# The front of a decoder layer, by quarters of the channels instead of halves

**Trace summary.** The page is one execution under the profiler, slowest core; times in us unless marked ns, Lnnn a source line. Parts: engine busy times, 40 slices in busy tenths (PEclk is TensorE's granted clock), DMA queues, the critical chain, the costliest instruction groups (busy, mean ns, idle before and its releaser), DMA issues. The chain is left out here.

```text
span 806.2 us, 16042 instructions; the slowest of 8 cores (795.3 to 806.2 us)
## 1 busy us (share of the span) xinstructions
PE 717.3 (89%) x6483; PEld 644.6 (80%) x6483; DVE 340.2 (42%) x771; ACT 369.0 (46%) x738; POOL 249.9 (31%) x168
## 2 busy tenths in 40 slices
PE   0588889999999979999898979999989998869798
PEld 0256778699899979988787879989879887759797
DVE  0249468000011144457867421333343343525574
ACT  1236647221112555544454435666655656425551
POOL 0303562211111731343655322232322313420233
PEclk9999999999999989999999999999999999989899
DMA  8954351382125665743335136545455456786871
GB/s 251 292 148 133 101 148 47 123 291 82 64 74 160 203 193 167 219 119 97 103 90 134 47 92 173 130 133 148 142 162 142 136 145 213 226 270 181 247 272 54
DMA packets 102481, 124.00 MB, mean 154 GB/s; under 512 B 27000, under 2 KB 76472, under 8 KB 102152
## 3 DMA queue, kind: packets, MB, share of 16 engines
q1 hardware_dynamic: 101832, 122.84, 51.1%
q10 hardware_dynamic: 576, 0.14, 0.1%
HBM read 98.47 MB, written 24.48 MB: 153 GB/s over the span
## 5 line engine op out<-in xcount | busy, mean ns | idle before, releaser
L1651 PE MATMUL attention_u<-h_hi,w_hi 128*128 128x264 f32 (+3 forms) x416 | 132.5, 318 | 11.6 <-POOL w_lo L2104 8.9
L1652 PE MATMUL attention_u<-h_lo,w_hi 128*128 128x264 f32 (+3 forms) x416 | 127.0, 305 | 0.0
L1653 PE MATMUL attention_u<-h_hi,w_lo 128*128 128x264 f32 (+3 forms) x416 | 126.6, 304 | 0.0
L2104 POOL TENSOR_TENSOR w_lo<-w_raw,w_hi 128x1024 fp32r<-128x1024 f32 x28 | 66.9, 2394 | 153.6 <-ACT w_hi L1820 153.6
L1651 PEld LDWEIGHTS attention_u<-h_hi,w_hi 128*128 128x128 f32 x416 | 81.2, 195 | 25.7 <-issue 17.5
L855 PE MATMUL hgrn_u<-h_hi,w_hi 128*128 128x344 f32 (+3 forms) x288 | 95.9, 333 | 0.0
L856 PE MATMUL hgrn_u<-h_lo,w_hi 128*128 128x344 f32 (+3 forms) x288 | 87.8, 305 | 0.2 <-issue 0.2
L857 PE MATMUL hgrn_u<-h_hi,w_lo 128*128 128x344 f32 (+3 forms) x288 | 87.7, 304 | 0.0
L1653 PEld LDWEIGHTS attention_u<-h_hi,w_lo 128*128 128x128 f32 x416 | 81.6, 196 | 0.0
L1652 PEld LDWEIGHTS attention_u<-h_lo,w_hi 128*128 128x128 f32 x416 | 81.4, 196 | 0.0
L420 PE MATMUL project_acc<-h_hi,w_hi 128*128 128x416 f32 (+2 forms) x224 | 74.5, 333 | 0.0
(11 more groups left out here) (271 smaller groups left out, 1540.3 us busy)
## 6 DMA issues: line engine op xcount, KB each, us to landing
w_raw<-in_w_qkv SPq DMA_DIRECT2D x36, 512.0 KB, 4.6
project_x<-in_xT SPq DMA_DIRECT2D x8, 1032.0 KB, 7.9
project_before_h<-in_w_ada SPq DMA_DIRECT2D x4, 2048.0 KB, 17.9
w_raw<-in_w_g SPq DMA_DIRECT2D x16, 512.0 KB, 5.1
w_raw<-in_w_b SPq DMA_DIRECT2D x12, 512.0 KB, 4.3
scratch_i_rows<-project_parts SPq DMA_DIRECT2D x16, 256.0 KB, 2.9
project_w_gate<-in_w_ada SPq DMA_DIRECT2D x2, 2048.0 KB, 13.3
hgrn_past_v<-scratch_i_rows SPq DMA_DIRECT2D x16, 256.0 KB, 3.5
```

What stands on the lines that cost most here:

```text
L1651: pe.matmul(to, w_hi[b][:, k, :], h_hi[:, k, c], start=(k == 0), stop=False)
L1652: pe.matmul(to, w_hi[b][:, k, :], h_lo[:, k, c], start=False, stop=False)
L1653: mm = pe.matmul(to, w_lo[b][:, k, :], h_hi[:, k, c], start=False, stop=(k == KD - 1))
L2104: pool.tensor_tensor(w_lo[b][:, :, :], w_raw[b][:, :, :], w_hi[b][:, :, :].bitcast(F32), ALU.subtract).then_inc(s["w_lo_done"], 1)
```

**Starting point.**

| | us |
|---|---|
| time, median of 3 | 807.61 (807.36 to 807.61) |
| the profiled execution's own time | 808.0 |
| its span, slowest core (core 3) | 806.2 |
| spans of all cores | 795.3 to 806.2 |
| TensorE busy | 717.3 (89%) |
| VectorE / ScalarE / GpSimd busy | 340.2 / 369.0 / 249.9 |
| TensorE, first 43.2 us: busy | 12.0 |
| TensorE, 43 to 200 us: all waits for h_lo | 11.2 in 3 waits |
| DMA bytes of a core, first 70 us | 15.00 MB |

**Computes.**

```python
shift, scale, gate = jnp.split(jax.nn.silu(c) @ w_ada + b_ada, 3, axis=-1)
h = rmsnorm(x, norm_gain) * (1 + scale[:, None]) + shift[:, None]
...
qa, ka, va, za, qb, fb, ib, zb, ga, gb = jnp.split(h @ w_in, cuts, axis=-1)
...
# attention branch, HGRN2 branch, gates, output projection
```

**Modification.** The channels of the front come in four quarters of two groups. A quarter's w_ada is two loads of 1 MB, two groups' shift and two groups' scale (256 columns of each row, 1 KB in one piece, where a part had 512 columns, 2 KB). A quarter of the values' weights is 0.5 MB. The loads alternate: x slice 0, values 0, w_ada 0, values 1, w_ada 1, x slice 1, and so on; the constants for later come behind x slice 2. ScalarE's first work waits for c alone. The first mean square is no longer folded by GpSimd: TensorE sums all 8 groups' squares (8 matmuls of 258 columns), in two steps behind ScalarE's two halves. Four blocks instead of three are taken by quarters.

```diff
+    EARLY = 4
+    pair = lambda q: range(2 * q, 2 * q + 2)
+    QUARTERS_OF_X = [(0, 0), (0, 1), (1, 0), (1, 1), (0, 2), (1, 2), (0, 3), (1, 3)]
...
-        def load_ada(sp, nth):
-            c = CHUNKS[nth]
-            sp.dma_start(w_ada[c], dr["w_ada"][c]).then_inc(ada_in[c], 16)
+        def load_ada(sp, q):
+            for kind in range(2):
+                sp.dma_start(w_ada[q][:, :, 2 * P * kind:2 * P * (kind + 1)], dr["w_ada"][2 * kind + q // 2][:, :, 2 * P * (q % 2):2 * P * (q % 2 + 1)]) \
+                  .then_inc(ada_in[q], 16)
...
         def sync_program(sp):
             load_x(sp, 0)
+            sp.dma_start(ones_d[:, :], dr["ones_d"]).then_inc(ones_in, 16)
+            sp.dma_start(t["eps"][:, :], dr["eps"]).then_inc(eps_in, 16)
+            load_values(sp, 0)
             load_ada(sp, 0)
-            load_values(sp, 0)
+            load_values(sp, 1)
             load_ada(sp, 1)
+            load_x(sp, 1)
+            load_values(sp, 2)
+            load_ada(sp, 2)
+            load_values(sp, 3)
+            load_ada(sp, 3)
+            load_x(sp, 2)
             for dst, src in LATER_SMALL:
                 sp.dma_start(dst, dr[src]).then_inc(later_small, 16)
-            load_x(sp, 1)
...
-            load_ada(sp, 2)
-            load_values(sp, 1)
-            load_ada(sp, 3)
-            for i in range(2, 5):
+            for i in range(3, 5):
                 load_x(sp, i)
...
+        def first_mean_square(pe):
+            pe.wait_ge(ones_in, 16)
+            for k in range(KD):
+                if k % 4 == 0:
+                    pe.wait_ge(s["sq_half_done"], k // 4 + 1)
+                mm = pe.matmul(ss_ps[:, 0:HC], ones_d[:, :], x_sq[:, k, :], start=(k == 0), stop=(k == KD - 1))
+            mm.then_inc(s["ss_done"], 1)
...
         def tensor_program(pe):
-            pe.wait_ge(first_small, 16 * len(FIRST_SMALL))
-            mean_square(pe, 0)
+            first_mean_square(pe)
             pe.wait_ge(s["silu_done"], 1)
             ada_part(pe, 0)
             pe.wait_ge(s["select_set"], 1)
             ada(pe, 0)
+            values(pe, 0, pair(0))
             ada_part(pe, 1)
+            values(pe, 1, pair(0))
             ada(pe, 1)
-            values(pe, 0, range(4))
+            for b in range(2):
+                values(pe, b, pair(1))
             mean_square(pe, 1)
             ada_part(pe, 2)
-            values(pe, 1, range(4))
+            for b in range(2, 4):
+                values(pe, b, pair(0))
             ada(pe, 2)
-            values(pe, 2, range(4))
+            for b in range(2, 4):
+                values(pe, b, pair(1))
+            values(pe, 0, pair(2))
             ada_part(pe, 3)
+            values(pe, 1, pair(2))
             ada(pe, 3)
+            for b in range(2, 4):
+                values(pe, b, pair(2))
             for b in range(VALUES):
-                values(pe, b, range(4, KD) if b < EARLY else range(KD))
+                values(pe, b, pair(3) if b < EARLY else range(KD))
                 if b in begun_after:
                     mean_square(pe, begun_after[b])
...
         def scalar_program(act):
...
-            act.wait_ge(first_small, 16 * len(FIRST_SMALL))
+            act.wait_ge(c_in, 16)
...
         def pool_program(pool):
-            for i in range(NH):
+            for i in range(1, NH):
                 fold(pool, i)
```

More of the change, by code:

```diff
@@ L199, in phase_project @@
     begun_after = {2 * i - 2 if i == 3 else 2 * i - 3: i for i in range(2, NH)}
-    EARLY = 3
+    EARLY = 4
     W = 32
-    CHUNKS = (2, 0, 3, 1)
+    pair = lambda q: range(2 * q, 2 * q + 2)
+    QUARTERS_OF_X = [(0, 0), (0, 1), (1, 0), (1, 1), (0, 2), (1, 2), (0, 3), (1, 3)]
     FC = NT // 5 // 4 * 4 + 4
@@ L233, in phase_project @@
         ones_raw = sb("ones_raw", [P, P])[:, :]
-        FIRST_SMALL = ((c_sb[:, :, :], "cT"), (ones_d[:, :], "ones_d"), (t["eps"][:, :], "eps"), (t["ident"][:, :], "ident"))
-        LATER_SMALL = ((b_sb[:, :], "b_ada"), (gain_sb[:, :], "norm_gain"), (ones_raw, "ones_h"), (t["gains"][:, :], "qk_gain"), (lb2[:, :, :], "lb"))
+        LATER_SMALL = ((ones_raw, "ones_h"), (t["gains"][:, :], "qk_gain"), (lb2[:, :, :], "lb"))
         before_h = [nc.alloc_sbuf_tensor_at(f"project_before_h{i}", [P, KD, NT], F32, offset=t["h_place"] + 4 * KD * NT * i) for i in range(2)]
-        w_ada = [before_h[c // 2][:, :, EACH * (c % 2) + HC:][:, :, 0:CH] for c in range(4)]
+        w_ada = [before_h[q // 2][:, :, EACH * (q % 2) + HC:][:, :, 0:CH] for q in range(4)]
         v_raw_half = [before_h[i][:, :, HC + CH:HC + CH + CH // 2] for i in range(2)]
@@ L244, in phase_project @@
         gate_ps, ss_ps = ada_ps[1][:, 16:24, :], ps("ss_ps", [P, CH], F32)
-        first_small, later_small = sem("first_small_loaded"), sem("later_small_loaded")
-        ada_in = [sem(f"w_ada{c}_loaded") for c in range(4)]
-        v_raw_in = [sem(f"v_raw{j}_loaded") for j in range(2)]
+        c_in, ident_in, bias_in, ones_in, eps_in = (sem(f"{x}_loaded") for x in ("c", "ident", "bias", "ones_d", "eps"))
+        later_small = sem("later_small_loaded")
+        ada_in = [sem(f"w_ada{q}_loaded") for q in range(4)]
+        v_raw_in = [sem(f"v_raw{q}_loaded") for q in range(4)]
         gate_in = [sem(f"w_gate{i}_loaded") for i in range(2)]
@@ L254, in phase_project @@
         stored = t["parts_stored"]
-        names = ("steps zeroed select_set c_exp_done silu_done lb_diff_done lb_exp_done part_done part_copied ada_done mod_done gate_mm_done sq_done folding fold_done ss_done log_done rstd_done "
+        names = ("steps zeroed select_set c_exp_done silu_done lb_diff_done lb_exp_done part_done part_copied ada_done mod_done gate_mm_done sq_half_done sq_done folding fold_done ss_done log_done rstd_done "
                  "t_done hi_done lo_done v_hi_done v_lo_done unit_done v_copied w_hi_done w_lo_done sig_done dve_out_done valid_set")
@@ L286, in lo_count @@
         def lo_count(i, k):
-            return KD * i + k + 1 if i > 1 else KD * (k // 4) + 4 * i + k % 4 + 1
+            return KD * i + k + 1 if i > 1 else 2 * QUARTERS_OF_X.index((i, k // 2)) + k % 2 + 1
         def load_x(sp, i):
@@ L293, in load_x, with load_values @@
             sp.dma_start(x_sb[i % 3][:, :, :], dr["xT"][:, :, half(i)]).then_inc(x_in[i % 3], 16)
-        def load_ada(sp, nth):
-            c = CHUNKS[nth]
-            sp.dma_start(w_ada[c], dr["w_ada"][c]).then_inc(ada_in[c], 16)
-        def load_values(sp, half):
-            k = slice(4 * half, 4 * half + 4)
-            sp.dma_start(v_raw_half[half], dr["w_i"][:, k, :].rearrange("p k (a c) -> p (k a) c", a=2)).then_inc(v_raw_in[half], 16)
+        def load_ada(sp, q):
+            for kind in range(2):
+                sp.dma_start(w_ada[q][:, :, 2 * P * kind:2 * P * (kind + 1)], dr["w_ada"][2 * kind + q // 2][:, :, 2 * P * (q % 2):2 * P * (q % 2 + 1)]) \
+                  .then_inc(ada_in[q], 16)
+        def load_values(sp, q):
+            rows = slice(4 * (q % 2), 4 * (q % 2) + 4)
+            sp.dma_start(v_raw_half[q // 2][:, rows, :], dr["w_i"][:, 2 * q:2 * q + 2, :].rearrange("p k (a c) -> p (k a) c", a=2)).then_inc(v_raw_in[q], 16)
         def value_stores_before(b):
@@ L357, in sync_program @@
                 sp.dma_start(store_of(n, u), out[unit % 4][:, 0:width_of(n, u)]).then_inc(stored[unit % 4], 16)
+        def first_mean_square(pe):
[5 more added lines that the diff above has]
+            mm.then_inc(s["ss_done"], 1)
         def mean_square(pe, i):
-            pe.wait_ge(s["fold_done"], i + 1)
+            pe.wait_ge(s["fold_done"], i)
             wait(pe, s["log_done"], i)
@@ L369, in part, with add_parts, ada_part, ada @@
             mm.then_inc(s["part_done"], 1)
-        def add_parts(pe, dst, f0, nth, sums):
+        def add_parts(pe, dst, columns, nth, sums):
             pe.wait_ge(s["part_copied"], nth + 1)
             for f in range(4):
-                mm = pe.matmul(dst[:, f0 + f, :], sums[:, f * P:(f + 1) * P], select[:, :], start=True, stop=True)
+                mm = pe.matmul(dst[:, columns[f], :], sums[:, f * P:(f + 1) * P], select[:, :], start=True, stop=True)
             return mm
[L378 to L384, removed]
+        def ada_part(pe, q):
+            pe.wait_ge(ada_in[q], 16 * 2)
+            wait(pe, s["part_copied"], q)
+            part(pe, acc[EARLY], w_ada[q])
+        def ada(pe, q):
+            add_parts(pe, ada_ps[q % 2], (*pair(q), *(KD + k for k in pair(q))), q, parts_sb[q]).then_inc(s["ada_done"], 1)
         def gate_part(pe, i):
@@ L391, in gate_sums @@
         def gate_sums(pe, i):
-            add_parts(pe, gate_ps, 4 * i, 4 + i, parts_sb[2 + i]).then_inc(s["gate_mm_done"], 1)
+            add_parts(pe, gate_ps, range(4 * i, 4 * i + 4), 4 + i, parts_sb[2 + i]).then_inc(s["gate_mm_done"], 1)
         def values(pe, b, channels=range(KD)):
@@ L454, in tensor_program, with first_square @@
                     gate_sums(pe, 1)
+        def first_square(act):
```

(110 more changed lines are left out.)

**Estimate beforehand.** TensorE bounds nearly everywhere; the changed front is bound by transfers. Landing at 48 us, plus 8, 5.6 and 4, starts block 4 at about 65.5 instead of 80.8: 15 us gained, 792.5 us, 8 in 10 between 786 and 799.5.

**Effect.** The edit cost 0.58% of the run time.

The changed kernel took 812.4 us (median), against 807.6 before: the ratio is 1.0058, with an interval of 1.0042 to 1.0074, which is a loss of 4.7 us (3.4 to 6.0). Ratios leave out executions in which the cores of a die ran at a lower clock, here one of 854.4 us, while that median takes it in. The profiled execution took 812.91 us with a span of 811.1 us; its slowest core is core 0, where the page before was that of core 3.

What follows compares the result with a forecast made beforehand.

Steps and rivals of the forecast that it cites:

- The front is bound by its transfers, the last quarter of w_ada lands at about 48 us, and the earlier quarters of the blocks fit into the gaps: Front: 1.7 MB in the first 10 us, remaining 11 MB in 37.5 us; blocks 0 to 3's earlier quarters fit before 56 us.
- The last quarters of blocks 0 to 3 begin at about 56 us, 8 us after the landing: Front on TensorE: 8 us estimated for two groups, 12.3 before for four; these quarters take 5.6 us, done at 61.6 us.
- The gain is the time by which block 4 of the values starts earlier, as what TensorE does later is untouched: End of the front: block 4 starts at about 65.5 instead of 80.8 us, so 15 us gained.
- Slice 2 costs 4 us of new waiting: Before block 4: slice 2 of x, prepared by VectorE behind the fronts' last quarters, adds an estimated 4 us of waiting.
- The first mean square by TensorE is worth little by itself: Start of the front: it frees GpSimd and lies ahead of the transfers; little gain by itself, no size given.
- The strongest way to slower, 1 KB pieces at 200 GB/s: Front's transfers: last quarter lands at 65 us, slice 2 costs 12, block 4 starts at about 90: 817 us; slower 0.04.

**Why the prediction was wrong.**

The main cause of the loss: h of the last channels of slices 0 and 1 came 6.1 us later (VectorE's first h_lo of them at 66.7 us in the mean of the cores, 60.6 before), and all the later slices hang on it, so that the values ended 4.4 us later (last copy at 162.8 us, 158.4 before) although TensorE had 8.3 us less to do behind that point. Of the 6.1 us, 3.4 are a longer path to that h_lo, on which a fold of GpSimd held VectorE up, and 2.7 a later start of that path on TensorE. The kernel lost 4.7 us (ratio 1.0058) where 15 were to be gained.

- **The front is bound by its transfers, the last quarter of w_ada lands at about 48 us, and the earlier quarters of the blocks fit into the gaps.** This is the first step that failed. The rate was near the forecast (296 to 316 GB/s in most stretches of the slowest core, 227 in one), but the last load of w_ada landed at 51.9 us in the mean of the cores, 3.9 us late. TensorE then took the last part (silu(c) times that quarter) only at 57.5 us, 5.6 us behind the landing: the earlier quarters of blocks 2 and 3 did not fit into gaps but stood ahead of it in TensorE's queue, which on the slowest core ran without a break from 50 us on. Nor was that queue the only bound: with the last part moved ahead in TensorE's and ScalarE's queues it started at 53.9 us, 1.9 us behind its landing, and the first h_lo of the last channels still came at 65.5, as on the slowest core the fold of slice 2 then lay over VectorE's scaling (3.97 us for two groups instead of 0.88).
- **The last quarters of blocks 0 to 3 begin at about 56 us, 8 us after the landing.** They began at 67.4 us. Of these 11.4 us too many, 3.9 are the landing, 5.6 the queue, and 1.9 the path from the part to the first matmul, which took 9.9 us instead of 8. Up to the first h_lo this path grew from 5.8 us before the change to 9.2, because ScalarE now squared slice 2 ahead of the last h, and GpSimd's fold of that square stopped VectorE: the step of the gain took 2.31 us instead of 0.17 and the scaling of two groups 2.36 instead of 0.88. With the two long additions of that fold left out (the mean square of slice 2 then takes in two of the eight channel groups) the path to h_lo was 6.3 us, that to the first matmul 7.0, the values ended 3.7 us sooner and the kernel took 808.7 us in the mean, against 812.2. With the square put back behind slice 0's last h, and nothing left out, the path to h_lo was 5.9 us, but the values ended only 1.5 us sooner, as slice 2 itself came later, and the kernel took 810.3 us. The square's new place came with the order of the quarters on ScalarE, and the prediction did not look at it. The Trainium skill (SBUF — State Buffer, "Who interferes with whom") says that a VectorE instruction with two SBUF inputs contends with a GpSimd instruction that reads SBUF. The trace agrees, as the step of the gain ended 0.02 us after the GpSimd addition that had started before it.
- **The gain is the time by which block 4 of the values starts earlier, as what TensorE does later is untouched.** This is the second step that failed, and the one that lets work drawn ahead count in full. Block 4 did start a little sooner (77.5 us in the mean of the cores, 78.8 before; 65.5 was forecast), and the values still ended 4.4 us later. TensorE's work alone did not set their end any more: slices 3 and 4 are loaded only when slices 0 and 1 are done, the first stores queue behind those loads, and slice 3's square behind the copy that needs them; TensorE waited 0.6 to 4.9 us for slice 3's mean square, for which it had waited on no core before. This chain is read from the rows; no run changed the buffers or the order of the stores. What a run does show: with two blocks in the front instead of four, 8.3 us more of it lay behind the first h_lo of the last channels, and the values ended 0.8 us sooner, not later (812.1 us in the mean for the kernel, as with four blocks). From before to after, those 8.3 us were worth 1.8 (the distance from that h_lo to the end of the values went from 97.8 to 96.0 us); TensorE's idle time between its first matmul on the last channels and the end of the values rose from 3.9 to 8.9 us.
- **Slice 2 costs 4 us of new waiting.** It was 2.0 to 3.5 us at block 4: about right, but the next wait, for slice 3, was not in the sum.
- **The first mean square by TensorE is worth little by itself.** Nothing here speaks against it; it was not tried alone.
- **The strongest way to slower, 1 KB pieces at 200 GB/s**, did not happen, though the last load of w_ada did land 2.2 us later than before (49.7 us); the way that did was the engines' order behind the transfers.

Left open: how much of the 4.4 us the later start of the path alone costs, and what the old order would gain if its folds were shorter.

**What to carry to other kernels.**

Work drawn ahead into a gap is worth only what the engine would otherwise have been late by; look for what the engine waits for behind the gap (here, by the rows, the buffers of the next slices), and move that chain, not the work. When steps are split in four, each engine's queue is passed four times, so read the order on all five engines: a step for the next slice put one place too early can stop the step that everything waits for. A transfer's landing is a lower bound of the start, and no more; and bytes summed over time do not tell when one load lands, as bytes of later loads are among them.

**What the runs showed of the hardware.**

- A short VectorE instruction beside a long GpSimd addition took the addition's time: 2.31 us instead of 0.17, and 3.71 instead of 0.91 for two h_lo (slice 0's second quarter, beside the fold of slice 1, on five of the eight cores). It goes the other way too: GpSimd's first addition took 4.53 us before, where VectorE's steps for h_lo ran beside it, and ended 2.27 us after the last of them; after the change it took 2.42 in all. The Trainium skill (SBUF — State Buffer, "SBUF: two separate sides") calls this an exclusive lock for the whole instruction, with which these rows agree.
- After TensorE's stands of 5.9 and 3.5 us on the slowest core the first matmuls of the values took 0.77 and 0.80 and then 0.63 us instead of 0.40. The granted clock was 0.50 (the lower level, 1.2 GHz) from 42 to 46 us and from 78 to 80, behind these stands, and 1.00 (2.4 GHz) again from 48 and from 82 us. So such a stand costs more than its length.
